# Retention gate products moved among the steps of the dilated attention's last pair

## The chip, the core and the metric

The kernel runs on one core of a Trainium2 chip. The metric is device time of one execution in microseconds (us); lower is better. The core has a matrix engine (PE in the profile, "TensorE"), a vector engine (DVE), a scalar engine (ACT), a general engine (POOL), and a queue that issues most loads (SP). Each engine runs its own list of instructions in a fixed order and waits on semaphores that the others raise.

## The reference, cut to what matters

Two transformer blocks on 512 tokens of width 1024. The change lies in the second block's mixer, which has a dilated attention branch, a retention branch and a gated merge:

```
proj = jnp.einsum('bsd,de->bse', xn, w_in)
q_a, k_a, v_a, q_r, k_r, v_r, g_r, gate_logits = jnp.split(proj, IN_SPLIT_POINTS, axis=-1)
...                       # dilated attention over q_a, k_a, v_a: 3 groups of 8 heads of 64
q_r = apply_rotary(q_r.reshape(B, S, RET_HEADS, RET_QK_DIM), cos, sin)      # 8 heads of 64
k_r = apply_rotary(k_r...) * (RET_QK_DIM ** -0.5)
log_g_fwd = jax.nn.log_sigmoid(ret_decay_fwd)
log_g_bwd = jax.nn.log_sigmoid(ret_decay_bwd)
ret = retention(q_r, k_r, v_r, log_g_fwd) + flipped retention(..., log_g_bwd)
ret = (ret - mu) * lax.rsqrt(var + NORM_EPS)
ret = ret * ret_gn_w
y_ret = jax.nn.silu(g_r) * ret
```

`g_r`, 512 x 1024, is the retention branch's gate. Its product with the weights is what the change moves.

## The kernel before, in words

The order of the work is written out by hand, one program for each engine, and a counting pass turns names of results (marks) into semaphore values. Weights come in pieces of 1 MB, in the order of one list (`pieces`), into three slots: a piece is loaded when the piece three places ahead of it has been used. A piece must be split into a high and a low part before the matrix engine can use it: ACT writes the high part (`split_high`), DVE the low part (`split_low`). `act_piece` and `dve_piece`, called with a label, split the piece that comes next in the list, one ahead of the piece named. A product of 128 x 512 results over a depth of 1024 is 24 matmuls, three for each 128 of the depth.

The dilated attention has four pairs of heads with four steps each. A step on the matrix engine is `turns_pe` (12 transposes of the previous step's probabilities), `scores_pe` (12 matmuls), `results_pe` (24 small matmuls of the previous step). In the first three pairs the projections of the next pair stand among the steps as items (`items_beside`). The last pair, steps 12 to 15, has no items; there the scores run one step ahead, and every second step keeps its probabilities in another room (`probs_of`, in the tile qs).

Then comes the retention branch. On the matrix engine: the gate (four pieces, eight tiles of 24 matmuls), q and k (eight products, called c4 = 0 to 3 of each, two to a piece), v (four pieces, 192 matmuls), then the eight heads. DVE computes the logarithms of the decays (`log_scratch`), the tables of decay for heads 0 to 4 (`decay_log_dve` two instructions, then ACT's Exp, then `decay_twice_dve`), the multiplication of the gate by the gain, and the rotations of q and k: four multiplications by the sine from PSUM and one addition, with POOL multiplying by the cosine beside it. The rotation of a product waits for ACT's copy of it (`r_raw`).

PSUM has eight banks, taken in turn; a bank that is taken waits for the mark of its last reader.

Of the kernel before, what the change touches and what calls it, by code (L numbers as in the profile page):

```python
# [12 lines left out]
ALU = mybir.AluOpType  # L13
# [180 lines left out]
class Net:  # L194
# [71 lines left out]
    def memory(self):  # L266
# [123 lines left out]
        carve_from(NT * S)  # L390
        self.y_ret = carve("y_ret", NT, D)
        ret_at = self.taken
# [7 lines left out]
        WIDE = S + (NT - 1) * P  # L400
        self.ahead, self.behind = (carve(n, WIDE, dt=F16) for n in ("ahead", "behind"))
        tables_at = self.taken
        memory_room = self.memT[:, :, :].rearrange("p k s -> p (k s)")
        self.tables = ([carve(f"decay_table{j}", WIDE) for j in range(2)]
                       + [memory_room[:, j * D:j * D + WIDE] for j in range(2)] + [self.shift[:, 0:WIDE]])
# [7 lines left out]
        carve_from(tables_at)  # L413
        self.log_scratch = carve("log_scratch", 5 * 16)
# [302 lines left out]
    def rows_to_T_pe(self, e, key, i, src, *ready, parts=(0, 4)):  # L717
        for b in parts:
            bank = self.banks.take(e, key, i, b)
            e.wait_ge(*self.at(*ready))  # L720
            turn = self.open_transposes if self.split_in_bank(key, i) else self.transposes
            turn(e, bank, [src[:, i, (b + j) * P:(b + j + 1) * P] for j in range(4)]).then_inc(
                *e.tick(key, "turned", i, b))
            self.banks.give((key, i, b), key, i, b)
# [1143 lines left out]

    def item_pe(self, e, pair, item):
        kind, n = item  # L1870
        if kind == "qk":
# [27 lines left out]

    def item_act(self, e, pair, item):  # L1900
        kind, n = item
        if kind == "qk":
# [16 lines left out]
    def item_dve(self, e, pair, item):  # L1919
        kind, n = item  # L1920
        if kind == "qk":
# [27 lines left out]
    def attention_pe(self, e):  # L1949
# [4 lines left out]
        for n in range(len(steps) + 1):  # L1954
# [17 lines left out]
            if n == last:  # L1972
                self.scores_pe(e, n + 1, *steps[n + 1])
            if n == len(steps):
# [20 lines left out]
    def turns_pe(self, e, n):  # L1995

        for hh in range(2):
            bank = self.banks.take(e, "apT", n, hh)
            e.wait_ge(*self.at("ap_scaled", n, hh))
            self.transposes(e, bank, [self.probs_of(n)[hh][:, j * P:(j + 1) * P] for j in range(4)]).then_inc(  # L2000
# [3 lines left out]
        self.transposes(e, bank, [self.probs_of(n)[hh][:, j * P:(j + 1) * P] for hh in range(2) for j in (4, 5)]).then_inc(  # L2004
# [22 lines left out]
    def attention_act(self, e):  # L2027
# [9 lines left out]
        for n in range(len(steps) + 1):  # L2037
            first, second, others = self.items_beside(n)
            last = len(steps) - DIL
            if n and (n <= last or n == len(steps)):  # L2040
                self.turned_act(e, n - 1)
            for item in first:
                self.item_act(e, *item)
            if n < len(steps):
                for hh in range(2):
                    pr, st = self.probs_of(n)[hh], self.softmax_column(n, hh)
# [3 lines left out]
            if last < n < len(steps):  # L2050
                self.turned_act(e, n - 1)
# [8 lines left out]

    def probs_of(self, n):

        if n >= DIL * (AH // 2 - 1) and n % 2:
            room = self.qs[AH // 2 % 2].rearrange("p g s -> p (g s)")
            return [room[:, hh * 6 * P:(hh + 1) * 6 * P] for hh in range(2)]
        return self.aprobs
# [18 lines left out]
    def attention_dve(self, e):  # L2085
# [4 lines left out]
        for n in range(len(steps)):  # L2090
# [7 lines left out]
            for hh in range(2):  # L2098
                pr, st = self.probs_of(n)[hh], self.softmax_column(n, hh)
# [15 lines left out]
    def largest_dve(self, e, n, hh, r):  # L2115

        pr, st = self.probs_of(n)[hh], self.softmax_column(n, hh)
# [34 lines left out]

    def ret_score_pe(self, e, h, j):
# [9 lines left out]
    def retention_pe(self, e):  # L2163
        e.begin("retention")
        banks, at = self.banks, self.at
        self.tokens_by_pe(e, "retention gate", "r_gate")
        for label in ("retention q", "retention k"):
            for c4 in range(4):
                if c4 % 2 == 0:
                    n = self.pe_piece(e, label)  # L2170
                bank = banks.take(e, label, c4)
                e.wait_ge(*self.piece_ready(n))
                self.product(e, bank[:, :], self.piece_cols(n, c4 % 2 * P, P), self.x_all, KD).then_inc(
                    *e.tick("pe", label, c4))
                if c4 % 2:
                    self.release(e, n)
                banks.give((label, c4), "r_sin", label, c4)
# [3 lines left out]
        for h in range(RH):  # L2181
# [3 lines left out]
            for i in self.first_turns(h):  # L2185
                self.rows_to_T_pe(e, "y_retT", i, self.y_ret, "r_out", 3, NT - 1, parts=(0,))
# [13 lines left out]

    def first_turns(self, h):
# [3 lines left out]
    def retention_act(self, e):  # L2205
        e.begin("retention")
        a, at = self.a, self.at
        e.wait_ge(*at("pe", "ay", DIL * (AH // 2) - 1))
# [5 lines left out]
        self.load_norm(e, "ret_norm", a["ret_gn_w_2"][0], None, "ffn1b", "normed", NT - 1)  # L2214
        y_, u_, l_ = (self.log_scratch[:, j * 16:(j + 1) * 16] for j in range(3))
# [4 lines left out]
        for half in range(2):  # L2220
            self.act_piece(e, "retention gate")
            self.act_piece(e, "retention gate")
            for i in range(NT):
                e.wait_ge(*at("pe", "retention gate", half, i, KD // 2))
                e.activation(self.y_ret[:, i, half * BANK:(half + 1) * BANK], self.bank("retention gate", half, i)[:, :],
                             ACT.Silu).then_inc(*e.tick("r_gate", half, i))
            for h in (2 * half, 2 * half + 1):
                self.decay_exp_act(e, h)
        for label in ("retention q", "retention k"):
            for c4 in range(4):  # L2230
# [18 lines left out]
        for h in range(RH):  # L2249
# [3 lines left out]
            for i in range(NT):  # L2253
                dst = self.y_ret[:, i, h * RV:(h + 1) * RV]
# [33 lines left out]
    def retention_dve(self, e):  # L2288
# [24 lines left out]
        for half in range(2):  # L2313
            self.dve_piece(e, "retention gate")
            self.dve_piece(e, "retention gate")
            for i in range(NT):
                dst = self.y_ret[:, i, half * BANK:(half + 1) * BANK]
                e.wait_ge(*at("r_gate", half, i))
                e.wait_ge(*at("ret_norm", "gain"))
                e.tensor_tensor(dst, dst, self.gain[:, half * BANK:(half + 1) * BANK], ALU.mult).then_inc(  # L2320
                    *e.tick("r_gained", half, i))
            if half:
                self.decay_twice_dve(e, 0)
                self.decay_twice_dve(e, 1)
            for h in (2 * half, 2 * half + 1):
                self.decay_log_dve(e, h)
# [1059 lines left out]
```

## Time and profile before

| | |
|---|---|
| runs of before | 3237.57, 3237.40, 3236.83 us (median 3237.4) |
| the profiled execution: span | 3237.6 us; the page has no other time of it, and it lies with the upper of the three runs, 0.2 us above the median |
| matrix engine busy | 3082.8 us, 95% of the span |
| DVE, ACT, POOL busy | 1377.5, 890.4, 194.1 us |
| mean granted clock of the matrix engine | 0.985 of full |
| last pair of the attention | about 1828 to 1856 us from the start |
| retention: gate, q and k, v, heads | about 1856 to 2060 us |

Busy time is summed over the span; the ends of matmuls are modelled, and neighbouring rows of one engine overlap a little, so start-to-start distances are the safer measure. A row of the timeline has the start in us, the duration in us, the engine, the line of the helper that issued it, the operation, the tile written and the tiles read, and in brackets the idle time ahead of it with what ended it.

### The profile page before, as it was taken

The numbers are of one execution on the slowest core, as the hardware profiler recorded it, in microseconds if no ns is written. First come the engines' busy times: TensorE is split into PE (matmuls) and PEld (weight loads), VectorE is DVE, ScalarE is ACT, GpSimd is POOL, SyncE is SP. The second block draws the span as 40 slices with busy tenths as digits, with TensorE's granted clock in tenths as the row PEclk, the third lists the DMA queues.
The fourth block names the chain that finished last, engine by engine and source line by source line (L and its number), as shares of the span: only waits on it lengthen the run. The fifth ranks groups of instructions, "written<-read, shape, count | busy, mean of one in ns | idle before, by whom it ended". The sixth has DMA issues, their size and how long they took to land.

```text
span 3237.6 us, 35048 instructions
## 1 busy us (share of the span) xinstructions
PE 3082.8 (95%) x14831; PEld 2160.6 (67%) x14831; DVE 1377.5 (43%) x2276; ACT 890.4 (28%) x1429; POOL 194.1 (6%) x182
## 2 busy tenths in 40 slices
PE   9999999999999999999999999999999999999996
PEld 7668688887667778888888787888443344344342
DVE  5675543335486553333767665534311111111112
ACT  3453332232244332222244442322111111111111
POOL 0000000000000000000211010000100000000000
PEclk9999999999999999999999999999999999999998
DMA  5122222333222222323222121134999999999997
GB/s 181 53 79 91 66 91 89 101 108 121 66 66 91 79 77 86 104 93 115 86 85 69 62 98 59 59 104 166 406 429 430 430 431 429 429 430 430 430 429 304
DMA packets 192100, 611.07 MB, mean 189 GB/s; under 512 B 13396, under 2 KB 130932, under 8 KB 166976
## 3 DMA queue, kind: packets, MB, share of 16 engines
q1 hardware_dynamic: 177440, 585.65, 46.4%
q10 hardware_dynamic: 9056, 18.83, 1.7%
q0 software_dynamic: 5440, 4.27, 0.4%
q8 instruction: 119, 1.95, 0.2%
q14 instruction: 45, 0.37, 0.0%
HBM read 600.30 MB, written 18.90 MB: 191 GB/s over the span
## 4 chain that ended last, share of the span: by engine, by line
PE 84%; DVE 9%; ACT 3%; issue 2%; DMA 2%; POOL 1%; ACTq 0%; SPq 0%; POOLq 0%; DVEq 0%
PE bank L123 81%; PE bank L126 3%; DVE gate_acc L141 2%; DMA highs<-in_moe_w 1%; DVE probs L144 1%; DVE aprobs L144 1%; DVE x_tok L141 1%; ACT probs L129 1%; DVE qs L138 1%; DVE piece_rounded L138 0%; POOL root L138 0%; ACT piece_high_rounded L129 0%; DVE stat L156 0%; DVE small L135 0%; ACT xT_low_rounded L129 0%
## 5 line engine op out<-in xcount | busy, mean ns | idle before, releaser
L138 DVE TENSOR_TENSOR piece_rounded<-piece,piece_high_rounded 128x2048 fp32r<-128x2048 f32 (+2 forms) x160 | 346.8, 2171 | 526.3 <-ACT piece_high_rounded L129 526.1
L123 PE MATMUL bank<-xT_rounded,piece_high_rounded 128*128 128x512 f32 (+1 forms) x1424 | 542.0, 381 | 9.6 <-DVE piece_rounded L138 4.9
L123 PE MATMUL bank<-xT_low_rounded,piece_high_rounded 128*128 128x512 f32 (+1 forms) x1424 | 539.2, 379 | 0.0
L123 PE MATMUL bank<-xT_rounded,piece_rounded 128*128 128x512 f32 (+1 forms) x1424 | 539.0, 379 | 0.0
L138 DVE TENSOR_TENSOR gate_and_hidden<-gate_and_hidden,bank 64x512 f32<-64x512 f32 x64 | 69.2, 1082 | 762.4 <-ACT gate_and_hidden L129 762.4
L129 ACT ACTIVATE piece_high_rounded<-piece 128x2048 fp32r<-128x2048 f32 (+2 forms) x160 | 288.1, 1804 | 254.5 <-DMA piece<-in_ffn_w_down 102.4
L123 PEld LDWEIGHTS bank<-xT_rounded,piece_high_rounded 128*128 128x128 f32 x1424 | 270.0, 190 | 61.7 <-DVE piece_rounded L138 5.5
L123 PEld LDWEIGHTS bank<-xT_rounded,piece_rounded 128*128 128x128 f32 x1424 | 270.0, 190 | 49.2
L123 PEld LDWEIGHTS bank<-xT_low_rounded,piece_high_rounded 128*128 128x128 f32 x1424 | 270.0, 190 | 48.5
L123 PE MATMUL bank<-xT,xeT 128*64 128x512 f32 x496 | 237.2, 634 | 58.4 <-issue 57.9
L123 PE MATMUL bank<-tail_pair,xeT 128*64 128x512 f32 x512 | 244.9, 634 | 0.5 <-DVE extra L135 0.5
L123 PE MATMUL bank<-piece_high,xeT 128*64 128x512 f32 x512 | 226.4, 595 | 0.3
L123 PE MATMUL bank<-highs,xeT 128*64 128x512 f32 x496 | 219.4, 595 | 0.0
L123 PEld LDWEIGHTS bank<-xT,xeT 128*64 128x64 f32 x496 | 69.8, 146 | 189.9 <-issue 189.7
L129 ACT ACTIVATE gate_and_hidden<-bank 64x512 f32<-64x512 f32 x64 | 37.8, 591 | 480.7 <-PE bank L123 480.7
L141 DVE SCALAR_TENSOR_TENSOR gate_acc<-hT,cols,gate_acc 128x512 f32<-128x512 f32 x240 | 163.2, 743 | 0.0
L123 PEld LDWEIGHTS bank<-piece_high,xeT 128*64 128x64 f32 x512 | 67.6, 137 | 130.9 <-issue 130.9
L138 POOL TENSOR_TENSOR root<-root,power 128x1 f32<-128x1 f32 (+2 forms) x60 | 60.9, 1016 | 1448.4 <-DVE root L135 1448.4
L123 PE MATMUL bank<-piece_high_rounded,hidT_rounded 128*128 128x512 f32 x352 | 137.2, 390 | 0.0
L123 PE MATMUL bank<-piece_high_rounded,hidT_low_rounded 128*128 128x512 f32 x352 | 137.0, 389 | 0.0
L123 PE MATMUL bank<-piece_rounded,hidT_rounded 128*128 128x512 f32 x352 | 137.0, 389 | 0.0
L123 PE MATMUL bank<-piece_high_rounded,xT_rounded 128*128 128x512 f32 (+1 forms) x320 | 120.2, 375 | 3.2 <-DVE piece_rounded L138 2.7
(350 smaller groups left out, 4832.1 us busy)
## 6 DMA issues: line engine op xcount, KB each, us to landing
tail_pair<-in_moe_w SPq DMA_DIRECT2D x32, 2048.0 KB, 21.8
highs<-in_moe_w SPq DMA_DIRECT2D x32, 2048.0 KB, 21.8
piece_high<-in_moe_w SPq DMA_DIRECT2D x31, 2048.0 KB, 17.3
xT<-in_moe_w SPq DMA_DIRECT2D x31, 2048.0 KB, 17.4
mT_pair<-in_moe_w SPq DMA_DIRECT2D x22, 2048.0 KB, 22.6
pieces<-in_moe_w SPq DMA_DIRECT2D x22, 2048.0 KB, 22.7
memory_norms<-in_moe_w SPq DMA_DIRECT2D x21, 2048.0 KB, 22.8
piece<-in_ffn_w_in SPq DMA_DIRECT2D x40, 1024.0 KB, 4.9
```

Source lines behind the costliest of these rows:

```text
L123: return self.engine.matmul(*a, **k) if self.engine is not None else Nothing()
L126: return self.engine.transpose(*a, **k) if self.engine is not None else Nothing()
L129: return self.engine.activation(*a, **k) if self.engine is not None else Nothing()
L138: return self.engine.tensor_tensor(*a, **k) if self.engine is not None else Nothing()
L141: return self.engine.scalar_tensor_tensor(*a, **k) if self.engine is not None else Nothing()
L144: return self.engine.tensor_tensor_reduce(*a, **k) if self.engine is not None else Nothing()
```

## The change

The eight tiles of the gate become eight items of 24 matmuls, two to each of steps 12 to 15 of the attention (kind "gate" in `items_beside`), and the first product of q follows step 15's transposes (kind "rq"). An item takes two tiles and half the depth, so two tiles are open over two items. The last pair's scores no longer run a step ahead, and the second room for probabilities is gone. ACT only copies a gate tile out of PSUM; its Silu comes later, once for each half of the gate (128x2048), and so does DVE's multiplication by the gain. The halves are kept in two places, `y_ret0` behind the low part of the tokens and the room of memT, and the decay tables 2 and 3 move from memT into the working room. The six small loads of the retention branch (two index tables, cosine, sine, decays, gain) are issued by ACT in step 13 and not after step 15. The decay tables' logarithms and exponentials of heads 0 to 3, which stood among the gate's instructions, now stand among those of q.

```
     def items_beside(self, n):
-        if n >= DIL * (AH // 2 - 1):
-            return [], [], []
         pair, r = n // DIL + 1, n % DIL
+        if n == DIL * (AH // 2):
+            return [(pair, ("rq", 0))], [], []
+        if pair == AH // 2:
+            return [(pair, ("gate", 2 * r))], [], [(pair, ("gate", 2 * r + 1))]
...
     attention_pe:
             for item in first:
                 self.item_pe(e, *item)
-            last = len(steps) - DIL
-            if n <= last:
+            if n < len(steps):
                 self.scores_pe(e, n, *steps[n])
-            elif n + 1 < len(steps):
-                self.scores_pe(e, n + 1, *steps[n + 1])
             for item in second:
                 self.item_pe(e, *item)
-            if 0 < n <= last:
-                self.results_pe(e, n - 1, *steps[n - 1])
-            elif n > last + 1:
-                self.results_pe(e, n - 2, *steps[n - 2])
-            if n == last:
-                self.scores_pe(e, n + 1, *steps[n + 1])
-            if n == len(steps):
+            if n:
                 self.results_pe(e, n - 1, *steps[n - 1])
...
+    def gate_item_pe(self, e, n):
+        half, part, label = n // 4, n % 2, "retention gate"
+        tiles = (0, 1) if n % 4 < 2 else (2, 3)
+        if n % 4 == 0:
+            self.held = [self.pe_piece(e, label) for _ in range(2)]
+        piece = self.held[part]
+        e.wait_ge(*self.piece_ready(piece))
+        for i in tiles:
+            bank = self.bank(label, half, i) if part else self.banks.take(e, label, half, i)
+            self.product(e, bank[:, :], lambda k: self.x_tile(i)(part * KD // 2 + k), self.piece_cols(piece, 0, BANK),
+                         KD // 2, first=(part == 0), last=(part == 1)).then_inc(*e.tick("pe", label, half, i, part))
...
     attention_act:
+            if n == len(steps) - DIL + 1:
+                self.retention_loads(e)
...
     retention_act, after the copy (r_raw) of each product c4 of q:
+                if label == "retention q" and c4 < 2:
+                    for h in (2 * c4, 2 * c4 + 1):
+                        self.decay_exp_act(e, h)
+                elif label == "retention q":
+                    half = c4 - 2
+                    for i in range(NT):
+                        e.wait_ge(*at("r_gate_copied", half, i))
+                    e.activation(self.y_ret[half], self.y_ret[half], ACT.Silu).then_inc(*e.tick("r_gate", half))
...
     retention_dve, after the rotation of each product c4 of q and k:
+                if label == "retention q" and c4 < 2:
+                    for h in (2 * c4, 2 * c4 + 1):
+                        self.decay_log_dve(e, h)
+                elif label == "retention q":
+                    for h in (2 * c4 - 4, 2 * c4 - 3):
+                        self.decay_twice_dve(e, h)
+                elif c4 < 2:
+                    rows = self.y_ret[c4]
+                    e.wait_ge(*at("r_gate", c4))
+                    e.wait_ge(*at("ret_norm", "gain"))
+                    e.tensor_tensor(rows, rows, self.row(self.gain[:, c4 * BANK:(c4 + 1) * BANK], BANK), ALU.mult)
```

The first place is DVE from the end of the decays' logarithms to the low part of the piece that the matrix engine needs for the first product of k. The `small<-root,log_scratch` row is the last of the logarithms; `qk_r` rows are the rotations of q; `piece_rounded` is a low part. Before, with the gate's instructions between the logarithms and q:

```order
L141 SCALAR_TENSOR_TENSOR small<-root,log_scratch 128x16
L138 TENSOR_TENSOR piece_rounded<-piece,piece_high_rounded 128x2048 x2
L138 TENSOR_TENSOR y_ret<-y_ret,norm_room 128x512 x4
L135 TENSOR_SCALAR decay_table_166<-behind,small 128x896
L141 SCALAR_TENSOR_TENSOR decay_table_166<-ahead,small,decay_table_166 128x896
L135 TENSOR_SCALAR decay_table_167<-behind,small 128x896
L141 SCALAR_TENSOR_TENSOR decay_table_167<-ahead,small,decay_table_167 128x896
L138 TENSOR_TENSOR piece_rounded<-piece,piece_high_rounded 128x2048 x2
L138 TENSOR_TENSOR y_ret<-y_ret,norm_room 128x512 x4
```

And now on DVE, where the logarithms are followed by one low part and the rotation of the first product of q (two rows); from there to the first low part of k:

```order
L135 TENSOR_SCALAR decay_table_164<-behind,small 128x896
L141 SCALAR_TENSOR_TENSOR decay_table_164<-ahead,small,decay_table_164 128x896
L135 TENSOR_SCALAR decay_table_165<-behind,small 128x896
L141 SCALAR_TENSOR_TENSOR decay_table_165<-ahead,small,decay_table_165 128x896
L141 SCALAR_TENSOR_TENSOR qk_r<-bank,sin_r 32x512 x4
L138 TENSOR_TENSOR qk_r<-qk_r,raw_r_172 128x512
L135 TENSOR_SCALAR decay_table_169<-behind,small 128x896
L141 SCALAR_TENSOR_TENSOR decay_table_169<-ahead,small,decay_table_169 128x896
L135 TENSOR_SCALAR decay_table_170<-behind,small 128x896
L141 SCALAR_TENSOR_TENSOR decay_table_170<-ahead,small,decay_table_170 128x896
L138 TENSOR_TENSOR piece_rounded<-piece,piece_high_rounded 128x2048
```

The four tables (eight instructions) moved from between the gate's parts to between the rotations of q, ahead of the low part for k; the gate's parts left this place. The second place is ACT over the same stretch, from the second logarithm on (`raw_r` rows are the copies `r_raw`, `piece_high_rounded` a high part). Before, up to the second two tables:

```order
L129 ACTIVATE log_scratch<-log_scratch 128x16
L129 ACTIVATE piece_high_rounded<-piece 128x2048 x2
L129 ACT_TABLE_LOAD
L129 ACTIVATE y_ret<-bank 128x512 x4
L129 ACT_TABLE_LOAD
L129 ACTIVATE decay_table_166<-decay_table_166 128x896
L129 ACTIVATE decay_table_167<-decay_table_167 128x896
L129 ACTIVATE piece_high_rounded<-piece 128x2048 x2
```

And now on ACT, up to the high part of k's first piece:

```order
L129 ACTIVATE log_scratch<-log_scratch 128x16
L129 ACTIVATE piece_high_rounded<-piece 128x2048
L129 ACTIVATE raw_r_171<-bank 128x512
L129 ACT_TABLE_LOAD
L129 ACTIVATE decay_table_164<-decay_table_164 128x896
L129 ACTIVATE decay_table_165<-decay_table_165 128x896
L129 ACTIVATE raw_r_172<-bank 128x512
L129 ACTIVATE decay_table_169<-decay_table_169 128x896
L129 ACTIVATE decay_table_170<-decay_table_170 128x896
L129 ACTIVATE piece_high_rounded<-piece 128x2048
```

The four exponentials, each of which waits for its table on DVE, moved ahead of the copy of the second product of q (two of them) and of the high part for k (all four); before, they stood behind the gate's Silus.

## Rows read from the trace of the kernel before

**Rows 1.** Busy times by stretch: length, PE, PEld, DVE, ACT, POOL, clock, DMA
```profile
1828.10:1856.40 28.30, 21.74 (x231) 16.59 (x228) 16.71 (x57) 16.97 (x38) 0.00 (x0) 1.00 0.19 71
...
1869.40:1946.10 76.70, 76.70 (x337) 63.23 (x338) 53.82 (x57) 28.08 (x29) 11.14 (x7) 1.00 0.29 95
```
**Rows 2.** Timeline of PE: one step with items, the next, the retention's start, v
```profile
1759.12 1.47 PE L126 MATMUL bank<-ident,aprobs 128*128 128x128 f32 x12
1760.35 0.48 PE L123 MATMUL bank<-xT_rounded,piece_high_rounded 128*128 128x512 f32 x1
...
1765.99 1.57 PE L123 MATMUL bank<-ks,qs 64*128 64x512 f32 x12
1767.49 1.53 PE L123 MATMUL bank<-aprobsT,vs 128*64 128x128 f32 x24
...
1774.53 0.60 PE L126 MATMUL bank<-ident,aprobs 128*128 128x128 f32 x4
1775.80 1.09 PE L126 MATMUL bank<-ident,aprobs 128*128 128x128 f32 x8 [0.67 <-DVE qs L138]
...
1790.83 1.76 PE L126 MATMUL bank<-ident,aprobs 128*128 128x128 f32 x12
...
1856.39 0.50 PE L123 MATMUL bank<-piece_high_rounded,xT_rounded 128*128 128x512 f32 x1
...
1869.40 0.50 PE L123 MATMUL bank<-piece_high_rounded,xT_rounded 128*128 128x512 f32 x1 [1.84 <-DVE piece_rounded L138]
...
1945.98 0.39 PE L123 MATMUL bank<-piece_high_rounded,xT_rounded 128*128 128x512 f32 x1
```
**Rows 3.** Timeline of DVE: the second probabilities scaled in that step
```profile
1771.65 0.62 DVE L135 TENSOR_SCALAR aprobs<-aprobs,small 128x768 f32<-128x768 f32 x1
```
**Rows 4.** Timeline of DVE from the end of the attention to the first low part
```profile
1857.13 0.69 DVE L138 TENSOR_TENSOR y_attT_low_rounded<-bank,y_attT_rounded 128x512 fp32r<-128x512 f32 x1 [6.71 <-ACT y_attT_rounded L129]
1863.26 0.18 DVE L141 SCALAR_TENSOR_TENSOR log_scratch<-root 128x16 f32<-128x16 f32 x1 [5.43 <-DMA root<-in_decays]
...
1867.05 4.49 DVE L138 TENSOR_TENSOR piece_rounded<-piece,piece_high_rounded 128x2048 fp32r<-128x2048 f32 x2 [1.00 <-ACT piece_high_rounded L129]
```
**Rows 5.** The tile y_ret: duration in ns min/median/max, first and last start
```profile
L129 ACT ACTIVATE y_ret<-bank x8: 599/599/599, 1872.5 to 1902.4; 128x512 f32<-128x512 f32 x8
L138 DVE TENSOR_TENSOR y_ret<-y_ret,norm_room x8: 691/693/694, 1873.1 to 1903.0; 128x512 f32<-128x512 f32 x8
```
**Rows 6.** Timeline of DVE: tables 0 and 1, two tables finished, two rotations
```profile
1882.01 0.69 DVE L135 TENSOR_SCALAR decay_table<-behind,small 128x896 f32<-128x896 f16 x1
...
1884.64 1.15 DVE L141 SCALAR_TENSOR_TENSOR decay_table<-ahead,small,decay_table 128x896 f32<-128x896 f16 x1
...
1903.65 0.49 DVE L138 TENSOR_TENSOR decay_table<-decay_table,ident 128x128 f32<-128x128 f32 x2
...
1913.11 2.84 DVE L141 SCALAR_TENSOR_TENSOR qk_r<-bank,sin_r 32x512 f32<-32x512 f32 x4
...
1916.78 2.84 DVE L141 SCALAR_TENSOR_TENSOR qk_r<-bank,sin_r 32x512 f32<-32x512 f32 x4
```
**Rows 7.** Timeline of ACT: an exponential and the two high parts behind it
```profile
1885.83 0.95 ACT L129 ACTIVATE decay_table<-decay_table 128x896 f32<-128x896 f32 x1 [0.96 <-DVE decay_table L141]
1886.69 3.71 ACT L129 ACTIVATE piece_high_rounded<-piece 128x2048 fp32r<-128x2048 f32 x2
```
**Rows 8.** Timelines of POOL and DVE: a cosine and a low part beside it
```profile
1930.54 1.65 POOL L138 TENSOR_TENSOR raw_r<-raw_r,cos_r 128x512 f32<-128x512 f32 x1 [4.14 <-ACT raw_r L129]
1930.96 3.38 DVE L138 TENSOR_TENSOR piece_rounded<-piece,piece_high_rounded 128x2048 fp32r<-128x2048 f32 x1
```
**Rows 9.** Timeline of PE: two earlier gaps; busy times of the stretch behind the first
```profile
1565.44 0.58 PE L123 MATMUL bank<-xT_rounded,piece_high_rounded 128*128 128x256 f32 x1 [4.86 <-DVE piece_rounded L138]
...
1577.65 0.36 PE L123 MATMUL bank<-xT_rounded,piece_high_rounded 128*128 128x256 f32 x1 [1.99 <-DVE xT_low_rounded L138]
...
1565.40:1571.00 5.60, 5.56 (x26) 5.56 (x27) 4.41 (x8) 0.92 (x1) 2.05 (x2) 0.50 0.00 0
```

More of the change, by code:

```diff
@@ L400, in memory @@
         WIDE = S + (NT - 1) * P
+        self.tables = [carve(f"decay_table{j}", WIDE) for j in range(2)]
         self.ahead, self.behind = (carve(n, WIDE, dt=F16) for n in ("ahead", "behind"))
[L402 to L405, printed above, removed]
+        self.log_scratch = carve("log_scratch", 5 * 16)
+        assert self.taken <= XT_LOW_AT - 5 * S // 4
+        carve_from(NT * S)
+        self.tables += [carve(f"decay_table{j}", WIDE) for j in (2, 3)] + [self.shift[:, 0:WIDE]]
         RING = len(self.tables)
@@ L715, in open_transposes, with rows_to_T_pe @@
         return ins
[L717 removed]
+    def rows_to_T_pe(self, e, key, i, src, *ready, parts=(0, 4), c0=0):
         for b in parts:
@@ L1867, in rotate_pool @@
         e.tensor_tensor(raw, raw, self.cos_a, ALU.mult).then_inc(*e.tick("a_cos", pair, n))
+    def gate_item_pe(self, e, n):
[9 more added lines that the diff above has]
+                         KD // 2, first=(part == 0), last=(part == 1)).then_inc(*e.tick("pe", label, half, i, part))
+            if part:
+                self.banks.give((label, half, i), "r_gate_copied", half, i)
+        if tiles[-1] == NT - 1:
+            self.release(e, piece)
     def item_pe(self, e, pair, item):
         kind, n = item
+        if kind == "gate":
+            return self.gate_item_pe(e, n)
+        if kind == "rq":
+            return self.rotated_pe(e, "retention q", n)
         if kind == "qk":
@@ L1898, in item_pe, with gate_item_act @@
             self.release(e, self.held[1])
+    def gate_item_act(self, e, n):
+        half, label = n // 4, "retention gate"
+        if n % 2 == 0:
+            self.act_piece(e, label)
+            return
+        for i in ((0, 1) if n % 4 < 2 else (2, 3)):
+            e.wait_ge(*self.at("pe", label, half, i, 1))
+            e.activation(self.y_ret[half][:, i, :], self.bank(label, half, i)[:, :], ACT.Copy).then_inc(
+                *e.tick("r_gate_copied", half, i))
     def item_act(self, e, pair, item):
         kind, n = item
+        if kind == "gate":
+            return self.gate_item_act(e, n)
+        if kind == "rq":
+            return
         if kind == "qk":
@@ L1920, in item_dve @@
         kind, n = item
+        if kind == "gate":
+            if n % 2 == 0:
+                self.dve_piece(e, "retention gate")
+            return
+        if kind == "rq":
+            return
         if kind == "qk":
@@ L1999, in turns_pe @@
             e.wait_ge(*self.at("ap_scaled", n, hh))
-            self.transposes(e, bank, [self.probs_of(n)[hh][:, j * P:(j + 1) * P] for j in range(4)]).then_inc(
+            self.transposes(e, bank, [self.aprobs[hh][:, j * P:(j + 1) * P] for j in range(4)]).then_inc(
                 *e.tick("pe", "apT", n, hh))
@@ L2165, in retention_pe @@
         banks, at = self.banks, self.at
-        self.tokens_by_pe(e, "retention gate", "r_gate")
         for label in ("retention q", "retention k"):
             for c4 in range(4):
[L2169 to L2177, printed above, removed]
+                if (label, c4) != ("retention q", 0):
+                    self.rotated_pe(e, label, c4)
         self.tokens_by_pe(e, "retention v", "r_v")
@@ L2199, in retention_pe, with rotated_pe, retention_loads @@
                 self.ret_score_pe(e, h + 1, NT - 1)
+    def rotated_pe(self, e, label, c4):
+        if c4 % 2 == 0:
+            self.held = self.pe_piece(e, label)
+        n = self.held
+        bank = self.banks.take(e, label, c4)
+        e.wait_ge(*self.piece_ready(n))
+        self.product(e, bank[:, :], self.piece_cols(n, c4 % 2 * P, P), self.x_all, KD).then_inc(
+            *e.tick("pe", label, c4))
+        if c4 % 2:
+            self.release(e, n)
+        self.banks.give((label, c4), "r_sin", label, c4)
     def first_turns(self, h):
         return {5: (0,), 6: (1, 2), 7: (3,)}.get(h, ())
[L2205 to L2208, printed above, removed]
+    def retention_loads(self, e):
+        a = self.a
+        e.wait_ge(*self.at("pe", "ay", DIL * (AH // 2 - 1) - 1))
         for name, dst, src in (("ahead", self.ahead, a["c_ahead"]), ("behind", self.behind, a["c_behind"]),
@@ L2219, in retention_act @@
         e.activation(l_, u_, ACT.Ln).then_inc(*e.tick("lg_log"))
[L2220 to L2228, printed above, removed]
+        e.wait_ge(*at("pe", "ay", DIL * (AH // 2) - 1))
         for label in ("retention q", "retention k"):
```

64 lines of the change are left out of this document (24 added, 40 removed).

## The prediction

> **What bounds the kernel now.** I read the busy times by stretch first, to see which engine has no idle time around the change. From 1869.4 to 1946.1 us the matrix engine is busy for all of its 76.7 us; in the last pair of the attention, 1828.1 to 1856.4, only for 21.74 of 28.30 [rows 1]. Its timeline then gives the gaps: 6.56 us inside the last pair, and 1.84 where the retention's second gate piece is not split in time [rows 2]. So some 8.4 us of idle matrix time lie at this place, and filling them is what the change can earn at most by idle time alone; all of the rest of the gate, q, k and v runs without a gap. The matrix engine's work behind this place (heads, merge, experts) is not touched, and I let a shift of v's start pass through to the end one for one. v starts at 1945.98 [rows 2]; the whole sum below is made against that number.
>
> DVE in the same stretch is busy for 53.82 of 76.7 us [rows 1], but that is an average: its idle time lies in the gate, where it only waits for Silus, and not in q and k. There a pair of products costs it two rotations of 3.67 us (start to start) [rows 6] and a low part of 2.25 (half of 4.49 for two) [rows 4], 9.6 us, against 10.94 of the matrix engine: the unbroken 76.58 us from 1869.40 to 1945.98 [rows 2] hold three quarters of the gate, q and k, 336 matmuls, 0.228 each and 5.47 for the 24 of a product. So there is 1.3 us of room to a pair, and the change puts work into exactly this stretch.
>
> **The pair, step by step.** In a step with two products the matrix engine needs, from transposes to transposes, 15.41 us (1759.12 to 1774.53), or 16.30 less a wait of 0.67, 15.63 (1774.53 to 1790.83) [rows 2]. The new steps 12 to 15 have the same content: two items of 24 matmuls, scores, results, transposes. I take 15.52. Nothing in the step should be late: the second probabilities are scaled at 1772.27 [rows 3], 4.7 us behind the end of the scores (1767.56), and the transposes that read them begin 7 us behind it [rows 2]. The copies on ACT (0.60 each, two to a step [rows 5]) stand behind the exponentials, where ACT, busy for 16.97 of 28.3 us now [rows 1], has room, and the banks that they free are taken again only by the next step's scores, 7 us on. ACT's six load issues in step 13 (they stood behind step 15, and the decays' landing ended 5.43 us of waiting on DVE [rows 4]) can delay a high part and so a low part by some 2 to 3 us; the 2.3 us of slack covers most of it. The order of the pieces on SP and of POOL's work is unchanged; the pieces are only released earlier, and the fourth gate piece, loaded when the first is released in step 13, is needed in step 14's second item, about a step later. After four steps, 62.1 us, come transposes, the first q product and the last results: a step without scores (1.50) and one product (5.64), 8.4 us. The attention then ends at 1828.1 + 62.1 + 8.4 = 1898.6 us. Call that zero. Before, the same work (gate, q0) was done at 1945.98 less seven products, 1907.7: the pair gives back 9.1 us, 0.7 more than the idle time, since the small matmuls' drains are filled too.
>
> **What is late next.** From zero on I follow DVE and ACT, in the order printed above.
> - The attention's last low part ends 1.43 us behind its results (1857.13 + 0.69 against 1856.39). From the first logarithm to the start of the low part it took 3.79 (1863.26 to 1867.05) [rows 4]; the decays have landed by now. So q's second piece is ready at 1.43 + 3.79 + 2.25 = 7.5. The matrix engine has finished q1 at 5.5 and waits 2.0, much as it now waits 1.84.
> - Rotation of q0, 3.67: 11.1. Tables 0 and 1: 1882.01 to 1885.79, 3.8 [rows 6]: 15.0. The rotation of q1 waits for ACT's copy, which stands behind the exponential of table 1: 0.86 to the next start [rows 7] and 0.60 for the copy (as a gate tile's [rows 5]): 16.4. Rotation: 20.1. Tables 2 and 3: 23.9. Then ACT's exponential of table 3 (0.86) and only then the high part of k's first piece, 1.86 (half of 3.71) [rows 7]: 26.6; low part: 28.9.
> - The matrix engine has q2 and q3 done at 7.5 + 10.9 = 18.4. It waits until 28.9: **10.5 us**. This is the new wait; all of k and v is queued behind it, and ACT's copies of k and so DVE's rotations wait for those in turn.
> - Rotations of q2 and q3, two pairs of tables finished (0.52 each [rows 6]) and the low part: 28.9 + 7.34 + 1.04 + 2.25 = 39.5, and 0.3 for a cosine: 39.8. The second k piece is in time (k1 ends beyond 39.8).
> - Rotation of k0, the gate's half by the gain, rotation of k1, the other half, low part of v's first piece: 2 x 3.67 + 3 x 2.25 = 14.1. The trace has no 128x2048 multiplication by the gain; it is between 4 x 0.69 = 2.77 (four of the old ones [rows 5]) and the 2.25 of a low part, same shape and operands in SBUF; I take 2.25, and 1.2 for a cosine ahead of the gain: 55.1. v starts at 55.2.
> - On the matrix engine k takes 21.9 from 28.9, and more if the clock falls: behind the gap of 4.86 us the clock was granted at 0.50, its 1.2 GHz level, for 5.6 us [rows 9], which costs 2.8. It is then at 53.6 and waits 1.6 for DVE, so that cost is hidden behind DVE's chain.
>
> v starts at 1898.6 + 55.2 = 1953.8 against 1945.98: **+7.8 us**. The removed parts (eight Silus, eight multiplications of 0.69, the table loads around them) were hidden behind matmuls and give nothing back.
>
> **What the cosines cost.** POOL's cosine held DVE up where it started first: the low part took 3.38 beside it and not 2.25 [rows 8], 1.1 more. Six cosines fall into the chain. If none meets a DVE instruction, the sum is 1.5 lower; if each does, 6 x 1.13 = 6.8 replace my 1.5 and it is 5.3 higher. I placed each by the times above: those that start during the sine multiplications I count at nothing, k1's at 1.2, q3's at 0.3. The Trainium skill (SBUF — State Buffer, Who interferes with whom) says that a DVE instruction with at most one SBUF operand does not contend and that otherwise the one that starts first blocks the other for its whole length; by it the sum is +7.8, and without it, by the row alone, up to +13.1. The trace of before agrees: the sines, with one operand in PSUM, are 2.84 in both rows [rows 6].
>
> **A second fall of the clock.** Behind the gap of 1.84 us the stretch from 1869.4 ran at full clock [rows 1, 2]; the shortest gap that I found with half clock behind it is that of 1.99 [rows 9]. The wait of 1.6 ahead of v is below both, so I take no fall there; as an upper end it costs what it costs behind the long gap, 2.8.
>
> **The rivals.**
> - Forecast: DVE's chain sets the start of v. Bounds: steps of 15.41 and no cosine met, -0.6 and -1.5, +5.7; and with steps of 15.63 (+0.5), gains of 2.77 (+1.0) and the second fall (+2.8), +12.1. Chance 0.70, of which 0.10 ends under +6.5 us, which is 0.2% of the time and about what a measurement of this kernel can tell from no change.
> - Faster: q's chain does not hold the matrix engine. It needs the low part of k at 18.4, 10.5 us sooner than I find; the tables and exponentials ahead of it are 7.6 + 1.5 + 0.9 = 10, so they would have to be done in the 10 us in which DVE waits for the last results. Then v starts at 5.5 + 2.0 + 32.8 = 40.3, 1938.9: -7.1, 3230.3 us. Against it: the order puts them behind. For it: only that rows of before show these instructions at no cost. It decides at a low part earlier than 21 (wait of 3 us). Chance 0.08.
> - About the same: the chain holds, but the matrix engine's gain in the pair is larger (dense steps below 15.41, since the waits in the old steps may be more than the bracketed 0.67) and DVE's instructions run closer: +1 to +6, 3241. Against it: each row is of the same shape. Chance 0.14.
> - The change doesn't do what it says: the items stretch the pair, because a low part (behind the loads in step 13, or the fourth gate piece, which is loaded only when the first is free) holds the scores back. Two waits of 2 to 3 us: +12 to +14 with the rest as forecast, 3250. For it: the slack is 2.3 us. Chance 0.08.
>
> **How the numbers follow.** The span of the profiled execution, 3237.6, with +7.8 is 3245.4; the median of the runs is 0.2 lower, so 3245.2. Slower by over 0.2%: 0.60 + 0.08 = 0.68. Same: 0.10 + 0.14 = 0.24. Faster: 0.08. The range 3240 to 3251 leaves out the faster case (0.08), the lower half of the same (0.06) and the upper part of the last (0.05). The forecast's own range is 3243 to 3249.
>
> **What would show it.** The pair: no bracketed idle on the matrix engine from 1828 to 1899, and the first q product's end within a microsecond of 1897. The chain: a wait of about 10 us on the matrix engine for a low part ahead of the first k product, with the clock at half behind it, and DVE without idle time from 1904 to 1954 but for some 1.5 and 2.7 us behind exponentials. If that wait is under 3 us, the step on the tables' place is wrong; if it is there and the total is the same or better, the shift is given back behind v, and my passing it through to the end is what failed.

## The result, and the profile after

The changed kernel takes 3244.07 us (median of 16 runs, 3241.89 to 3246.65), the kernel before 3237.29 in as many runs: a ratio of 1.0022 with a 95% interval of 1.0015 to 1.0029, slower by some 7 us. The interval holds the prediction's line of 0.2%, so on which side of it the true ratio lies is not settled; that the kernel became slower is clear. The profiled execution has a span of 3240.1 and took 3241.89 us.

The stretches ahead of the change took 2.6 us less in this execution than in that of before, so times are counted from the transposes that open the last pair: 1825.50 here, 1828.12 before. In the trace of before these transposes and the first head's results are:

```profile
1828.12 1.47 PE L126 MATMUL bank<-ident,aprobs 128*128 128x128 f32 x12
...
1994.19 3.84 PE L123 MATMUL bank<-v_r,weigh 128*128 128x128 f32 x32
```

The busy times by stretch (length, PE, PEld, DVE, ACT, POOL, clock, DMA share, GB/s), of the pair, q's first piece, q's second with the wait, k, and v; they answer to [rows 1]:

```profile
1825.50:1895.50 70.00, 70.00 (x445) 56.51 (x443) 26.04 (x61) 29.14 (x50) 0.00 (x0) 1.00 0.33 111
1895.50:1903.10 7.60, 5.89 (x29) 4.48 (x25) 4.62 (x12) 5.88 (x7) 1.85 (x1) 1.00 0.05 14
1903.10:1924.70 21.60, 11.14 (x49) 8.90 (x49) 16.50 (x20) 8.46 (x9) 4.17 (x3) 0.82 0.28 92
1924.70:1947.00 22.30, 22.30 (x86) 18.20 (x87) 21.41 (x28) 8.99 (x8) 9.75 (x5) 0.87 0.15 48
1947.00:1995.00 48.00, 47.21 (x206) 38.20 (x206) 20.95 (x18) 15.06 (x15) 2.28 (x2) 1.00 0.24 77
```

The matrix engine is now busy for all of the pair's 70 us; the hole lies in the third stretch, 11.14 of 21.60, and there and behind it the clock is below full. Cut finer, it stands at 0.50 in the later part of the hole and for 5.7 us behind it:

```profile
1917.00:1920.00 3.00, 0.00 (x0) 0.00 (x0) 2.45 (x3) 1.40 (x2) 0.00 (x0) 0.50 0.58 223
...
1924.70:1930.40 5.70, 5.70 (x14) 4.44 (x15) 5.41 (x10) 5.39 (x4) 2.35 (x2) 0.50 0.00 0
```

The matrix engine's timeline, against [rows 2] (the pair's first step and its second, the second q product, which follows the last results, then the first products of q's second piece, of k and of v, and the first head's results):

```profile
1825.50 1.47 PE L126 MATMUL bank<-ident,aprobs 128*128 128x128 f32 x12
1840.91 1.47 PE L126 MATMUL bank<-ident,aprobs 128*128 128x128 f32 x12
...
1895.57 0.50 PE L123 MATMUL bank<-xT_rounded,piece_high_rounded 128*128 128x512 f32 x1
...
1903.05 0.50 PE L123 MATMUL bank<-xT_rounded,piece_high_rounded 128*128 128x512 f32 x1 [1.71 <-DVE piece_rounded L138]
...
1924.68 0.79 PE L123 MATMUL bank<-xT_rounded,piece_high_rounded 128*128 128x512 f32 x1 [10.46 <-DVE piece_rounded L138]
...
1950.28 0.47 PE L123 MATMUL bank<-piece_high_rounded,xT_rounded 128*128 128x512 f32 x1 [0.79 <-DVE piece_rounded L138]
...
1998.60 3.84 PE L123 MATMUL bank<-v_r,weigh 128*128 128x128 f32 x32
```

v starts 124.8 us behind the pair's start (1950.28 - 1825.50), before 117.9 (1945.98 - 1828.12): +6.9, about the whole difference of the medians. Three waits for a low part now stand where there was one of 1.84. On DVE (the attention's last low part, q's second piece, the rotation of q1, k's first piece, a gain, v's first piece) and ACT (the last of the second two exponentials, then the high part of k's first piece), against [rows 4, 5, 7]:

```profile
1896.32 0.69 DVE L138 TENSOR_TENSOR y_attT_low_rounded<-bank,y_attT_rounded 128x512 fp32r<-128x512 f32 x1 [11.36 <-ACT y_attT_rounded L129]
...
1900.70 2.29 DVE L138 TENSOR_TENSOR piece_rounded<-piece,piece_high_rounded 128x2048 fp32r<-128x2048 f32 x1 [1.00 <-ACT piece_high_rounded L129]
...
1912.07 2.84 DVE L141 SCALAR_TENSOR_TENSOR qk_r<-bank,sin_r 32x512 f32<-32x512 f32 x4 [1.58 <-ACT raw_r L129]
...
1922.34 2.29 DVE L138 TENSOR_TENSOR piece_rounded<-piece,piece_high_rounded 128x2048 fp32r<-128x2048 f32 x1 [2.81 <-ACT piece_high_rounded L129]
...
1938.68 2.29 DVE L138 TENSOR_TENSOR y_ret<-y_ret,norm_room 128x2048 f32<-128x2048 f32 x1
...
1946.75 3.38 DVE L138 TENSOR_TENSOR piece_rounded<-piece,piece_high_rounded 128x2048 fp32r<-128x2048 f32 x1
```

```profile
1919.56 0.95 ACT L129 ACTIVATE decay_table<-decay_table 128x896 f32<-128x896 f32 x1 [0.96 <-DVE decay_table L141]
1920.41 1.89 ACT L129 ACTIVATE piece_high_rounded<-piece 128x2048 fp32r<-128x2048 f32 x1
```

The matrix engine's wait of 10.46 us ends with the low part at 1922.34, which waited 2.81 for the high part at 1920.41, which stood behind the exponential.

### The profile page after: what moved, and what is told of

Read it like the earlier page. It is cut to its first block, busy times and chain, and to the rows that moved or that the text cites. A ratio compares the mean times of both kernels' runs of the same rounds, so it can differ in the third digit from the quotient of the medians.

```text
span 3240.1 us, 35040 instructions
## 1 busy us (share of the span) xinstructions
PE 3081.4 (95%) x14831; PEld 2159.3 (67%) x14831; DVE 1374.1 (42%) x2270; ACT 892.7 (28%) x1430; POOL 199.6 (6%) x182
## 4 chain that ended last, share of the span: by engine, by line
PE 82%; DVE 10%; ACT 3%; DMA 3%; issue 3%; POOL 1%; SPq 0%; ACTq 0%; POOLq 0%; DVEq 0%
PE bank L123 78%; PE bank L126 3%; DVE gate_acc L141 2%; DMA highs<-in_moe_w 2%; DVE probs L144 1%; DVE piece_rounded L138 1%; DVE x_tok L141 1%; ACT probs L129 1%; DVE qs L138 1%; ACT piece_high_rounded L129 0%; DVE qk_r L141 0%; DVE aprobs L144 0%; POOL root L138 0%; DVE stat L156 0%; DVE small L135 0%
```

## The experiments

**Overview.** Times in us; "pair to heads" runs from the pair's first transposes to the first head's results in the profiled execution. All runs of a line share a chip with their runs of before (median 3237.45, 3236.97 and 3237.46 in the three groups).

| kernel | pair to v | pair to heads | median | ratio to before, 95% interval |
|---|---|---|---|---|
| before | 117.9 | 166.1 | 3237.3 | |
| changed | 124.8 | 173.1 | 3244.1 | 1.0022 (1.0015 to 1.0029) |
| act_order | 121.1 | 171.0 | 3243.5 | 1.0017 (1.0008 to 1.0026) |
| tables_in_v | 112.8 | 161.1 | 3233.3 | 0.9988 (0.9978 to 0.9997) |
| before_tables_in_q | 125.5 | 173.7 | 3244.0 | 1.0022 (1.0013 to 1.0032) |
| late_loads | 130.0 | 178.3 | 3251.7 | 1.0044 (1.0030 to 1.0057) |
| gains_late | 123.8 | 172.0 | 3242.0 | 1.0016 (1.0007 to 1.0025) |
| act_gains | 118.3 | 170.9 | 3242.8 | 1.0017 (1.0008 to 1.0026) |
| tables_gains | 110.4 | 160.9 | 3232.0 | 0.9985 (0.9976 to 0.9994) |
| tables_gains_first | 110.2 | 160.9 | 3232.7 | 0.9986 (0.9977 to 0.9995) |
| gains_in_v | 110.3 | 158.5 | 3231.1 | 0.9981 (0.9972 to 0.9990) |
| all_in_v | 108.3 | 156.5 | 3230.3 | 0.9977 (0.9968 to 0.9986) |

**1. Only ACT's order (act_order).** The second q product is copied ahead of the first two exponentials, and k's high part is made ahead of the other two.

```
     retention_act, q:
                     self.act_piece(e, label)
+                if label == "retention q" and c4 == 2:
+                    for h in range(2, 4):
+                        self.decay_exp_act(e, h)
...
-                if label == "retention q" and c4 < 2:
-                    for h in (2 * c4, 2 * c4 + 1):
+                if label == "retention q" and c4 == 1:
+                    for h in range(2):
                         self.decay_exp_act(e, h)
```

> Theory (DVE's chain of tables and low parts sets the start of v): ACT's copy of the second q product and the high part of k's first piece no longer stand behind the exponentials, so DVE's two waits there (1.58 and 2.81 us in the changed kernel) vanish. The matrix engine's wait ahead of the first k product falls from 10.5 to about 6 us, and v starts 4.4 us sooner after the pair's start (about 120.4 against 124.8): about 3239.7 us. Rival (the items stretch the pair, and the time is lost there): no change, 3244. Rival (the half clock behind the wait is what costs): the wait shrinks, v starts no sooner, 3244.

The matrix engine at the first k product and at v, and the busy times behind the latter:

```profile
1922.21 0.80 PE L123 MATMUL bank<-xT_rounded,piece_high_rounded 128*128 128x512 f32 x1 [6.01 <-DVE piece_rounded L138]
...
1948.55 0.47 PE L123 MATMUL bank<-piece_high_rounded,xT_rounded 128*128 128x512 f32 x1 [2.86 <-DVE piece_rounded L138]
```

```profile
1948.50:1953.50 5.00, 4.95 (x15) 3.93 (x16) 4.74 (x7) 1.91 (x1) 1.04 (x1) 0.66 0.34 131
```

The wait fell by 4.45 us as the theory said, and v starts 3.7 sooner. But now 2.86 of wait stand ahead of v, the clock is at 0.66 behind it, and the heads come only 2.1 sooner. The medians can't be told apart. The chain is confirmed; what it pays out was over-estimated (4.4 us at v's start, 3239.7 us). Of the 4.45, DVE took back 0.75, since from the first low part of k to that of v it needs 26.25 us and not 25.5, and the second fall of the clock 1.6 (v to heads 49.9 us, in the changed kernel 48.3).

**2. The tables in v (tables_in_v).**

```
     retention_act, q:
-                    for h in (2 * c4, 2 * c4 + 1):
-                        self.decay_exp_act(e, h)
     retention_dve, q:
-                    for h in (2 * c4, 2 * c4 + 1):
-                        self.decay_log_dve(e, h)
...
-                        self.decay_twice_dve(e, h)
     retention_dve, v, half 0:
             self.dve_piece(e, "retention v")
+                for h in range(4):
+                    self.decay_log_dve(e, h)
             self.dve_piece(e, "retention v")
...
+        for h in range(5):
+            self.decay_twice_dve(e, h)
     retention_act, v, half 0, ahead of the copies:
+                for h in range(4):
+                    self.decay_exp_act(e, h)
```

> The tables of heads 0 to 3 are made in v, where DVE has idle time, and not among q's rotations. Theory: DVE reaches the low part of k's first piece at 17 us behind the last attention results, before the matrix engine has finished q (18.4): the wait of 10.5 us vanishes with the half clock behind it, and v starts 11.5 to 13.7 us sooner than in the changed kernel (the two multiplications by the gain may leave a wait of 1 to 2 us ahead of v): about 3231.5 us, 6 below the kernel before. Rival (items stretch the pair): about 3244, the wait moves elsewhere. Rival (the tables cost the same anywhere): the wait returns ahead of the first head, since head 0 needs table 0 at the end of v, 3240 or more.

The matrix engine's waits from q to v, of which there are two, ahead of q's second piece and ahead of v:

```profile
1902.68 0.50 PE L123 MATMUL bank<-xT_rounded,piece_high_rounded 128*128 128x512 f32 x1 [1.71 <-DVE piece_rounded L138]
...
1937.90 0.47 PE L123 MATMUL bank<-piece_high_rounded,xT_rounded 128*128 128x512 f32 x1 [2.28 <-DVE piece_rounded L138]
```

The wait ahead of k is gone; v starts 12.0 us sooner than in the changed kernel, and the time falls below that of before. The tables cost nothing in v: from v to the heads it takes 48.3 us, as in the changed kernel. Both rivals fall. The median lies 1.8 above the forecast of 3231.5.

**3. The kernel before with the tables in q (before_tables_in_q).** The mirror of 2: the gate stays behind the pair, and `decay_log_dve`, `decay_exp_act` and `decay_twice_dve` of heads 0 to 3 move from the gate to q, in the changed kernel's order.

> The kernel before, with its gate behind the pair, but the tables of heads 0 to 3 among q's rotations in the order of the changed kernel; nothing else is changed. Theory: the matrix engine waits for the low part of k's first piece although there are no items in the pair: about 5.7 us (the chain begins a little earlier than there, behind the last gains), and up to 2.8 more if the clock falls: 3243 to 3246 us. Rival (the items in the pair cost the time): no change against the kernel before, 3237.

The matrix engine at the first product of k:

```profile
1928.27 0.77 PE L123 MATMUL bank<-xT_rounded,piece_high_rounded 128*128 128x512 f32 x1 [6.17 <-DVE piece_rounded L138]
```

A wait at the same place appears without any item in the pair, 6.17 us here (5.7 expected) against 10.46 in the changed kernel, and the kernel is 6.5 us slower. So the place of the tables alone is enough to make the wait.

**4. The six loads behind step 15 again (late_loads).**

```
     attention_act:
-            if n == len(steps) - DIL + 1:
-                self.retention_loads(e)
     retention_act:
+        self.retention_loads(e)
```

> The six small loads are issued behind step 15 again, the rest as in the changed kernel. Theory: DVE's logarithms wait for the decays as they did before (5.43 us), all of the chain behind them moves by that: v starts about 5.4 us later, 3249.5 us. Rival (the loads among step 13 delay the splits and stretch the pair): the pair gets shorter, and the time is 3244 or lower.

The first logarithm on DVE's timeline:

```profile
1902.88 0.17 DVE L141 SCALAR_TENSOR_TENSOR log_scratch<-root 128x16 f32<-128x16 f32 x1 [5.07 <-DMA root<-in_decays]
```

In the changed kernel it stands without a wait:

```profile
1896.92 0.17 DVE L141 SCALAR_TENSOR_TENSOR log_scratch<-root 128x16 f32<-128x16 f32 x1
```

All behind it, v and the heads, moves by 5.2 us. The pair is not shorter (70.1 us to the last results in both). The early loads are therefore a part of the change that pays. The median moved by 7.7, over five runs. The spans of the two profiled executions differ by 7.6 too; of these 0.8 lie ahead of the pair and 1.6 behind the first head's results, and what made them is not known.

**5. Only the gains late (gains_late), and both edits (act_gains).** The gains stand behind the rotations of k2 and k3.

```
-                elif c4 < 2:
-                    rows = self.y_ret[c4]
+                elif c4 >= 2:
+                    rows = self.y_ret[c4 - 2]
```

> Only the two 128x2048 multiplications by the gain move, from the first half of k to behind the first low part of v (behind the rotations of k2 and k3). Theory: in the changed kernel the low part for v ends only 0.79 us behind the matrix engine's last k product, since the half clock has already made k longer; so just those 0.8 us can be won: 3243.3, not to be told from 3244. Rival (the gains set the start of v): they are 4.6 us of DVE's chain, and the time falls by about 4.5, to 3239.5.

> Both edits: the copy of q1 and the high part for k ahead of the exponentials, and the gains behind the first low part of v. With the first edit alone the wait ahead of k fell by 4.45 us, but 2.86 us of wait appeared ahead of v, and the clock fell behind it. Theory: without the gains that wait is gone too, k's 23.5 us set the start of v, at 118.2 us behind the pair's start (124.8 in the changed kernel, 117.9 before): about 3237.5, as the kernel before. Rival (the edits are worth no more than each by itself): 3242.5.

gains_late won 1.1 us up to the heads, near the 0.8 of the theory. act_gains missed (3242.8 for 3237.5): v starts at 118.3 as forecast, but 13.5 us later the matrix engine has waited for v's second piece, whose low part now stands behind the gains. DVE, then the matrix engine:

```profile
1953.00 2.28 DVE L138 TENSOR_TENSOR memT<-memT,norm_room 128x2048 f32<-128x2048 f32 x1
1955.20 4.49 DVE L138 TENSOR_TENSOR piece_rounded<-piece,piece_high_rounded 128x2048 fp32r<-128x2048 f32 x2
```

```profile
1957.54 0.50 PE L123 MATMUL bank<-piece_high_rounded,xT_rounded 128*128 128x512 f32 x1 [2.43 <-DVE piece_rounded L138]
```

That and the half clock behind it cost 4.3 us (v to heads 52.6, in the changed kernel 48.3): I had counted the gains at nothing there without looking at what is queued behind them.

**6. Tables and gains (tables_gains), and the low part of q's second piece first (tables_gains_first).** The second kernel calls `act_piece` and `dve_piece` for q ahead of the logarithms.

> Tables of heads 0 to 3 in v, and the gains behind the first low part of v. With the tables alone a wait of 2.28 us was left ahead of v. Theory: it vanishes, v starts as soon as the matrix engine has done k, 38.3 + 1.7 us behind the last attention results: 2.3 us below the tables alone, 3231. Rival (POOL's cosines or the later gains hold the heads back): no gain, 3233, or a new wait in the heads.

> As the one before, and the low part of q's second piece ahead of the decays' logarithms on DVE (its high part on ACT too). Theory: the low part is ready about 4.9 us behind the last attention results, the matrix engine has q1 done at 5.5, so the wait of 1.71 us ahead of q2 is gone, and nothing else in q, k and v waits: v starts about 9 us sooner after the pair's start than in the kernel before (108.8 against 117.9), 3229. Rival: the high part on ACT comes too late behind the attention's last copy, or the logarithms delay the rotations, and the wait moves on: 3231.

Both keep a wait in the middle of v for the same reason as act_gains. In tables_gains v starts 2.4 us sooner than in tables_in_v, as expected, but the heads only 0.2 sooner, for the matrix engine waits in v:

```profile
1951.37 0.50 PE L123 MATMUL bank<-piece_high_rounded,xT_rounded 128*128 128x512 f32 x1 [2.01 <-DVE piece_rounded L138]
```

The second also moved a wait and won nothing; the matrix engine ahead of k and in v:

```profile
1913.90 0.50 PE L123 MATMUL bank<-xT_rounded,piece_high_rounded 128*128 128x512 f32 x1 [1.55 <-DVE piece_rounded L138]
...
1949.03 0.50 PE L123 MATMUL bank<-piece_high_rounded,xT_rounded 128*128 128x512 f32 x1 [2.20 <-DVE piece_rounded L138]
```

The logarithms, now behind that low part, hold back k's: DVE is at them from 1900.46 to 1904.33, ahead of the rotation of q0.

**7. The gains behind v's second low part (gains_in_v), and the logarithms there too (all_in_v).** The second kernel also keeps the low part of q's second piece first, and has the logarithms of the decays ahead of the tables, behind the second `dve_piece` below. The first `dve_piece` there makes the low part of v's second piece, the second that of the third, so the tables come one low part later than in tables_in_v.

```
     retention_dve, v, half 0:
             self.dve_piece(e, "retention v")
+                for g in range(2):
+                    rows = self.y_ret[g]
...
             self.dve_piece(e, "retention v")
+                for h in range(4):
+                    self.decay_log_dve(e, h)
```

> Tables of heads 0 to 3 in v as before, and both multiplications by the gain there too, but behind the low part of v's second piece and not ahead of it. With the gains ahead of that low part the matrix engine waited 2.01 us for it in the middle of v. Theory: that wait vanishes and no other takes its place but the 1.71 us ahead of q2: the first head's results come 158.9 us behind the pair's start (160.9 with the gains ahead, 166.1 in the kernel before, 173.1 in the changed one), about 3230 us. Rival (the gains cost DVE's time wherever they stand): a wait of about 2 us comes up behind them, 3232.

> As gains_in_v, and the logarithms of the decays stand in v too, ahead of the tables; the low part of q's second piece is the first thing on DVE behind the attention. Theory: it ends 4.9 us behind the last attention results, ahead of q1's end at 5.5, so the wait of 1.71 us ahead of q2 goes, and k's first low part, which the logarithms held back by 1.55 us in the run with the low part first, is in time: no wait in q, k and v, the first head's results 157.2 us behind the pair's start, 3228.5 us. Rival (the tables now end too late for the first head, since logarithms, gains, two low parts and tables need some 21 of v's 44 us): a wait for a weighed product ahead of the first results, 3231 or more.

All that is left of waits on the matrix engine from the pair to 2025 us in all_in_v (total, times, longest):

```profile
PE bank L123 <- DVE weigh L138: 3.0, 3, 1.3
```

These are the heads' own, which before has as well (3.0 us in three waits up to 2035). No wait is left in q, k and v; v starts 108.3 us behind the pair's start, 9.5 sooner than in the kernel before. At 3230.3 us all_in_v has the lowest median, 7 below before and some 14 below the changed kernel (gains_in_v's 3231.1 can't be told from it), and up to the heads both kernels lie within 0.7 us of what was expected (158.5 for 158.9, 156.5 for 157.2); the medians lie 1 to 2 us above it.

## Why the prediction was right, step by step

- **The pair.** The first step took 15.41 us (1840.91 - 1825.50) where 15.52 was taken, there is no bracketed idle, and the prediction's zero, the end of the attention (1895.57), comes 70.1 us behind the pair's start, forecast 70.5. all_in_v, which has nothing else in the way, brings v 9.5 us forward: the 9.1 that the pair was said to give back are real.
- **The new wait.** 10.46 us against 10.5, its end 29.1 us behind zero against 28.9. Its parts were right too: 1.58 behind the exponential of table 1 (1.4), 2.81 behind that of table 3 (2.7), 1.71 ahead of q2 (2.0). Experiments 2 and 3 show the cause from both sides: take the tables out and it is gone; put them there in the kernel before and one of 6.17 comes.
- **The clock.** The granted clock fell to 0.50, the 1.2 GHz level, within the gap and stayed there for 5.7 us behind its end. k took 24.8 us up to the end ahead of v's wait, 24.7 forecast. As forecast it was hidden behind DVE's chain, but only just: gains_late, which takes the gains out of that chain, won 1.0.
- **The cosines.** 1.5 was counted, 1.2 for k1's and 0.3 for q3's; 1.2 was found, 0.1 where q3's cosine met q2's addition (0.80 for 0.69 at 1927.61) and 1.1 at v's low part, where none was placed. That the totals agree is luck: k1's cosine did not start ahead of the gain, as the prediction had it, but behind it. POOL's cosine is 1.29 by itself and was stretched to 2.79 and 3.22 where a gain had started first; the second then held v's low part (3.38 for 2.28):

```profile
1912.04 1.29 POOL L138 TENSOR_TENSOR raw_r<-raw_r,cos_r 128x512 f32<-128x512 f32 x1 [7.89 <-ACT raw_r L129]
...
1939.32 2.79 POOL L138 TENSOR_TENSOR raw_r<-raw_r,cos_r 128x512 f32<-128x512 f32 x1 [3.08 <-ACT raw_r L129]
...
1944.76 3.22 POOL L138 TENSOR_TENSOR raw_r<-raw_r,cos_r 128x512 f32<-128x512 f32 x1 [2.65 <-ACT raw_r L129]
```

  The gain itself was 2.29, so the price of 2.25 was right. By the Trainium skill (SBUF — State Buffer, Who interferes with whom) the order of issue decides which of the two blocks the other. These rows agree: the second cosine ends 1.14 us behind the gain that started first (1942.11 against 1940.97), near its own 1.29, and the sine at 1912.07, with an operand in PSUM, is 2.84 beside the first cosine, which keeps its 1.29.
- **The start of v.** +7.8 was the sum, +6.9 is measured, and here it passes through: the medians differ by 6.8. Over the other kernels the medians follow the shift at the heads less closely, within 2.4 us (all_in_v: 9.5 sooner at the heads, 7.1 below before in time). The 0.9 is the pair's 0.4 and DVE's 0.5. The profiled span of 3237.6 is no device time (in the changed kernel's profiled execution the device time lies 1.8 above the span), but with the 0.2 taken off the sum starts in effect from the median of the three runs, 3237.4, which held (3237.29 in sixteen). The time of 3244.07 lies 1.1 under the forecast of 3245.2, 0.9 of it from v's start.
- **The rivals.** "Faster" needed the low part of k earlier than 21 us behind zero; tables_in_v has it at 18.0 (1910.89 + 2.28 on DVE, zero 70.1 behind the pair's 1825.13) and is faster, while act_order has it at 24.6 (1919.87 + 2.28, zero at 1897.54) and is slower. The turning point of 21 lies between the two; nearer than that it was not tested. In the changed kernel the low part came at 29.1, so the condition was not met. The pair was not stretched, and the "about the same" case needed a larger gain in the pair than there is.

The wait ahead of v at which a second fall was put at nothing was 0.79 and had none. But the reason given, the length of the gap, does not hold in general (below).

## What to carry to other kernels

In this kernel, filling an engine's idle time paid only where the helpers' work that had lain beside it still had a cover (tables_in_v against the changed kernel). So list, for the stretch that loses it, what each helping engine must do before the next operand is ready, in its order. Work with a late due time (tables, gains) belongs behind the splits that the bound engine waits for next, not ahead of them; and after each move ask again what is queued behind it, as the gains ahead of v's second low part show.

## What the hardware showed

The length of a gap does not tell whether the clock falls. Behind waits of 2.28 (tables_in_v), 2.01 and 2.20 us (tables_gains, tables_gains_first) it stayed at full; behind 2.43 (act_gains) and 2.86 (act_order) it fell, but so it did behind the shorter gap of 1.99 in [rows 9]. That gap stands behind transposes and the others behind products, so lengths alone are not the whole comparison; but the waits of the heads, below, are alike in all executions. The busy times behind the 2.28 in tables_in_v, and behind the 1.99 in before:

```profile
1937.90:1943.00 5.10, 5.10 (x23) 4.23 (x24) 4.81 (x8) 2.54 (x3) 1.00 (x1) 1.00 0.43 168
```

```profile
1577.60:1580.00 2.40, 2.35 (x12) 2.38 (x13) 1.00 (x1) 1.37 (x1) 0.00 (x0) 0.56 0.99 394
```

In the heads, where the waits are 1.35 at most, one head ran partly at half clock in eight of the twelve profiled executions and in four not, before and changed among the latter. The fifth head's results in all_in_v and in gains_in_v:

```profile
2013.60 5.44 PE L123 MATMUL bank<-v_r,weigh 128*128 128x128 f32 x32 [1.35 <-DVE weigh L138]
```

```profile
2015.87 3.81 PE L123 MATMUL bank<-v_r,weigh 128*128 128x128 f32 x32 [1.34 <-DVE weigh L138]
```

The first row is all_in_v's, the second that of gains_in_v. In the fifth head this costs 1.6 us (5.44 less 3.81), since no wait follows that could absorb it: of the 2.0 us by which all_in_v leads at the first head 0.4 are left at the last (207.6 and 207.9 us behind the pair's start). What decides on such a fall stays open; no run was made for it.
